# Serving MoE experts four per iteration, in tiles whose column groups hold different experts

## The chip, the cores and the metric

One core of a Trainium2 chip runs the whole program. Times are device microseconds from one launch; the figure compared is the median of several runs. One execution was also taken by the hardware profiler, and everything read from "the trace" is of that one. The engines are TensorE (PE, with its weight loads as PEld), VectorE (DVE), ScalarE (ACT), GpSimd (POOL) and SyncE (SP, which here only issues DMAs).

## The reference: what is computed

One inference step of a hybrid decoder layer, in fp32, for 512 prompt tokens and 8 x 4 decode tokens, 544 together, D = 1024. Attention with caches, a short convolution and the projections come first (about 40% of the time here, and not touched by the change). Then comes a mixture of experts: 64 experts, each with gate and up matrices 1024 x 256 and a down matrix 256 x 1024, of which a router picks 8 per token, and one shared expert:

```
scores = sigmoid(xt @ w_router); sel = scores + b_router
...                                   # top 4 of 8 groups, then top 8 experts
w = scores[eidx] / sum * 2.5;  gates = one_hot(eidx) * w
a = einsum('nd,edf->nef', xc, w_gate_e)
b = einsum('nd,edf->nef', xc, w_up_e)
hc = silu(a) * b * gc[..., None]
routed = einsum('nef,efd->nd', hc, w_down_e)
shared = (silu(xt @ w_gate_s) * (xt @ w_up_s)) @ w_down_s
x = x + g2 * (routed + shared)
```

544 tokens times 8 make 4352 pairs of a token and an expert, 68 to an expert on the average. The kernel computes only these pairs, in fp32.

## The kernel before

The program is one block with a stream of instructions for each engine, written by hand in order; semaphores tie the streams together. Nothing reorders them. SBUF is one tensor `mem`, so every buffer in it shows as "mem" in the profile, and the eight PSUM banks are `pb0` to `pb7`.

Routing happens on the chip. DVE finds the chosen experts of each token (mask `r_m`). `ranks()` on PE multiplies this mask with a triangle and with ones (L1290, L1293), which gives each token's rank within its expert and each expert's count. DVE turns the counts into tiles: an expert with n tokens gets ceil(n / 128) tiles of 128 slots, the tiles of all experts stand in one list, and their number over 2 is the trip count. The normalized rows h2 and the gates lie in DRAM (`h2_d`, h_d in the profile), the result is summed in `y_d`, into which the shared expert's output is written first.

The expert loop runs `groups` times over two tiles (ET = 2), whose buffers alternate. For a tile t of one expert e:

- `one_hot` (DVE, L1726) compares each token's place with the 128 slots; `slots` (PE, L1338) multiplies it with token numbers, `rows` (DVE, L1733 to L1736) makes row indices, empty slots pointing at dummy rows. This is for tile t + 2.
- `gather` (POOL, L721) fetches the tokens' rows from DRAM by an indirect DMA.
- `x_turn` (PE, helper line L982) transposes 128 x 1024 into `xT` over pb4 and pb5, which ACT (L957) and DVE (L1744) copy out.
- gate and up (L1367): the weights are the stationary operand, 128 x 128, and the tokens of `xT` the moving one, 128 wide: 32 matmuls into pb0 and pb1. ACT takes silu (L968), DVE multiplies (L1769) into `he`.
- down (L1379): `he` is stationary, the weights move, 512 wide: 4 matmuls into pb2 and pb3. ACT (L974) and DVE (L1774) scale by the gate and copy out.
- the scatter (POOL, L740) adds the 128 rows to `y_d` by an indirect DMA that accumulates. Each waits for the one before, since two may hit the same token.
- SP loads 1 MB each of gate, up (L575) and down weights (L578) as soon as PE has finished with the buffer: there are two sets.

A matmul in fp32 shows as two records of the PE, each with a weight load: two passes. A matmul whose output has 32 or 64 partitions uses a group of 32 or 64 of the array's columns, given by where the output starts in PSUM. The kernel before does that at several places away from the loop: `quarters` (L1063) puts the 32 sample rows' matmuls on four groups of 32 in turn, and L1183 and L1186 write 64 partitions.

Of the kernel before, what the change touches and what calls it, by code (L numbers as in the profile page):

```python
# [18 lines left out]
BF16 = mybir.dt.bfloat16  # L19
# [50 lines left out]
ET = 2  # L70
MAXT = NE + NTOK * 8 // P + ET

# [15 lines left out]
for _name, _w in (("ident", P), ("flip", P), ("iota", P), ("upper", P), ("ones", P), ("smask", SW), ("negt", P), ("slot", 16),  # L88
                  ("tri8", 64), ("dummy", 1), ("negdummy", 1), ("iotacol", 1), ("each", P + NS)):
    CST[_name] = (_off, _w)  # L90
    _off += _w
# [3 lines left out]
def constants():  # L95
# [22 lines left out]
    put("negt", np.broadcast_to(-P * i, (P, P)))  # L118
# [129 lines left out]
def build(nc, a, out):  # L248
# [19 lines left out]
    with ExitStack() as ctx:  # L268
# [72 lines left out]
        def const(name, parts=P, w=None):  # L341
# [36 lines left out]
        zero = at(m_mod, ET * HROW)  # L378
        g2 = [at(m_kn, D), at(m_att + 2 * D, D)]

        xg = [at(m_mod + HROW * i, HROW) for i in range(ET)]
        xT = [at(m_att + D * i, KD, P) for i in range(ET)]
        yo = [at(m_cv + D * i, D) for i in range(ET)]
        sge = [at(m_cv + 2 * D + FE * i, 2, P) for i in range(ET)]
        he = [at(m_cv + 2 * D + 2 * FE + FE * i, 2, P) for i in range(ET)]
        oneh = [at(m_kn + D + RW * i, RW).bitcast(BF16).rearrange("p (k n) -> p k n", k=TILES) for i in range(ET)]
        m_gu, m_dn = (m_hT, m_smp), (m_ring, m_smp + 4 * D)
# [4 lines left out]
        ecol = tensor(1)  # L392
        fcnt = tensor(1, parts=1)
        fpair = r_t8[0:1, 0:P]
        slotb = tensor(8).bitcast(BF16)
        ix = [tensor(1).bitcast(I32) for _ in range(ET)]
        ixs = [tensor(1).bitcast(I32) for _ in range(ET)]
        imt = tensor(3)
# [8 lines left out]
        s_cT, s_smallT = sem("s_cT"), sem("s_smallT")  # L407
        s_bmm, s_bev, s_bvw, s_tsmm, s_ts = sem("s_bmm"), sem("s_bev"), sem("s_bvw"), sem("s_tsmm"), sem("s_ts")
# [15 lines left out]
        s_sco, s_snew, s_snT, s_sS, s_smx, s_sex, s_sP, s_sPTp, s_sPT, s_spv, s_sO = (sem(n) for n in (  # L424
            "s_sco", "s_snew", "s_snT", "s_sS", "s_smx", "s_sex", "s_sP", "s_sPTp", "s_sPT", "s_spv", "s_sO"))
        s_csx, s_csT, s_cso, s_conv = sem("s_csx"), sem("s_csT"), sem("s_cso"), sem("s_conv")
# [11 lines left out]
        s_lg, s_rz, s_sc, s_su, s_sg, s_hs, s_sd_, s_ysh, s_M, s_G, s_gw, s_rank, s_ecol, s_eT, s_meta = (  # L438
            sem(n) for n in ("s_lg", "s_rz", "s_sc", "s_su", "s_sg", "s_hs", "s_sd_", "s_ysh", "s_M", "s_G", "s_gw",
                             "s_rank", "s_ecol", "s_eT", "s_meta"))  # L440
# [4 lines left out]
        s_oneh, s_im, s_ix, s_tp, s_xa, s_xd, s_gc, s_upg, s_up, s_si, s_he, s_dn, s_ya, s_yd, s_ixs, s_sca = (  # L445
            sem(n) for n in ("s_oneh", "s_im", "s_ix", "s_tp", "s_xa", "s_xd", "s_gc", "s_upg", "s_up", "s_si", "s_he",
                             "s_dn", "s_ya", "s_yd", "s_ixs", "s_sca"))
        s_ga = [sem(f"s_ga{i}") for i in range(ET)]
        s_wgu = [sem(f"s_wgu{i}") for i in range(ET)]
        s_wdn = [sem(f"s_wdn{i}") for i in range(ET)]  # L450
# [66 lines left out]
        def _(eng):  # L517
# [50 lines left out]

            eng.wait_ge(s_meta, 1)
            groups = eng.value_load(meta[0:1, P:P + 1], min_val=1, max_val=P // ET - 1)  # L570

            def weights(s, e, i):
                eng.wait_ge(s_up, ET * i + s + 1)
                for q, name in ((0, "w_gate_e"), (1, "w_up_e")):
                    eng.dma_start(wgu[s][:, q], a[name][0, bass.ds(e, 1)].rearrange("e (p k) f -> p (e k) f", p=P)  # L575
                                  ).then_inc(s_wgu[s], 16)
                eng.wait_ge(s_dn, 2 * (ET * i + s + 1))
                eng.dma_start(wdn[s], a["w_down_e"][0, bass.ds(e, 1)].rearrange("e (k p) n -> p (e k) n", p=P)  # L578
                              ).then_inc(s_wdn[s], 16)
            eng.wait_ge(s_su, 4)  # L580
            for s in range(ET):
                if s:
                    eng.wait_ge(s_ysh, 2 * TILES - 2)
                weights(s, eng.value_load(meta[0:1, s:s + 1], min_val=0, max_val=NE - 1), 0)
            with eng.Fori(1, groups) as i:
                for s in range(ET):
                    weights(s, eng.value_load(meta[0:1, bass.ds(ET * i + s, 1)], min_val=0, max_val=NE - 1), i)
            for s in range(ET):
                eng.wait_ge(s_wdn[s], 16 * groups)

# [3 lines left out]
            for s in range(ET):  # L594
                eng.wait_ge(s_wgu[s], 32 * groups)
# [9 lines left out]
        def _(eng):  # L605
# [90 lines left out]
            eng.dma_start(h2_d[NTOK:TR, :], zero[:, 0:HROW]).then_inc(s_zw, 16)  # L696
# [3 lines left out]
            for s in range(2):  # L700
                for dst, src in bcast(g2[s], 5, s == 1):
                    eng.dma_start(dst, src).then_inc(s_g2, 16)
# [5 lines left out]
            eng.wait_ge(s_meta, 1)  # L708
            groups = eng.value_load(meta[0:1, P:P + 1], min_val=1, max_val=P // ET - 1)

            gathers, added = eng.alloc_register("gathers"), eng.alloc_register("added")
            eng.reg_mov(gathers, 1)
# [1095 lines left out]
```

## Time and profile before

| | us |
|---|---|
| median of 3 runs | 1417.46 (1413.55 to 1418.98) |
| the profiled execution | 1412.75 |
| its span, first to last instruction | 1410.3 |
| PE busy | 1291.8 (92%) |
| DVE / ACT / POOL busy | 567.0 / 227.7 / 252.6 |
| expert loop, first gate matmul to last down | 610.8 to 1384.4 |

DMA moved 381.66 MB in the execution. The chain that ended last is PE for 79% of the span, L1367 33% and L1379 15%. A PE that is shown busy is a model: matmuls overlap, and the mean length of one contains the time for its operands to arrive. The time from the start of one to the start of the next is what it costs in a row of equals.

### The profile page before, as it was taken

The numbers are of one execution on the slowest core, as the hardware profiler recorded it, in microseconds if no ns is written. First come the engines' busy times: TensorE is split into PE (matmuls) and PEld (weight loads), VectorE is DVE, ScalarE is ACT, GpSimd is POOL, SyncE is SP. The second block draws the span as 40 slices with busy tenths as digits, with TensorE's granted clock in tenths as the row PEclk, the third lists the DMA queues.
The fourth block names the chain that finished last, engine by engine and source line by source line (L and its number), as shares of the span: only waits on it lengthen the run. The fifth ranks groups of instructions, "written<-read, shape, count | busy, mean of one in ns | idle before, by whom it ended". The sixth has DMA issues, their size and how long they took to land.

```text
span 1410.3 us, 23178 instructions
## 1 busy us (share of the span) xinstructions
PE 1291.8 (92%) x8215; PEld 951.9 (67%) x8215; DVE 567.0 (40%) x1468; ACT 227.7 (16%) x466; POOL 252.6 (18%) x272
## 2 busy tenths in 40 slices
PE   6899786789999979999999999999999999999992
PEld 1455443345677556568888888888888888888882
DVE  3445674432446355323333333333333333333334
ACT  1421110000333022021111111111111111111110
POOL 1001122112120200012222222222222222212221
PEclk9999898899899998999999999999999999999996
DMA  9865676645762931389999999999999999999985
GB/s 299 282 190 199 192 259 239 181 138 175 251 189 91 348 126 64 110 293 338 341 339 336 345 339 337 346 330 341 336 345 341 342 332 345 348 330 332 323 277 156
DMA packets 115166, 381.66 MB, mean 271 GB/s; under 512 B 15030, under 2 KB 54475, under 8 KB 97680
## 3 DMA queue, kind: packets, MB, share of 16 engines
q1 hardware_dynamic: 77816, 262.86, 50.5%
q0 software_dynamic: 29680, 86.18, 24.9%
q10 hardware_dynamic: 7636, 32.17, 6.5%
q8 instruction: 22, 0.36, 0.1%
q14 instruction: 12, 0.09, 0.0%
HBM read 354.65 MB, written 72.70 MB: 303 GB/s over the span
## 4 chain that ended last, share of the span: by engine, by line
PE 79%; DMA 11%; DVE 5%; SPq 2%; issue 2%; ACT 1%; ACTq 0%; DVEq 0%; POOLq 0%
PE pb L1367 33%; PE pb L1379 15%; DMA mem<-in_w_ada 8%; PE pb L1095 7%; PE pb L982 5%; PE pb L1249 3%; DMA mem<-in_w_up_e 2%; PE pb L1099 2%; PE pb L1005 2%; PE pb L1227 2%; PE pb L1308 2%; SPq L543 1%; PE pb L1327 1%; PE pb L1170 1%; PE pb L1183 1%
## 5 line engine op out<-in xcount | busy, mean ns | idle before, releaser
L1367 PEld LDWEIGHTS pb<-mem 128*128 128x128 f32 x4224 | 481.3, 192 | 35.3 <-issue 28.5
L1367 PE MATMUL pb<-mem 128*128 128x128 f32 x4224 | 482.9, 276 | 2.1 <-DMA mem<-in_w_up_e 1.2
L1379 PE MATMUL pb<-mem 128*128 128x512 f32 x528 | 239.9, 597 | 0.0
L1379 PEld LDWEIGHTS pb<-mem 128*128 128x128 f32 x528 | 95.3, 190 | 96.6 <-issue 94.5
L721 POOL DMA_INDIRECT mem<-h_d,mem x68 | 70.4, 1035 | 475.4 <-DVE mem L1736 253.1
L1769 DVE TENSOR_TENSOR mem<-pb,mem 128x256 f32<-128x256 f32 x66 | 28.0, 425 | 301.6 <-PE pb L1367 301.6
L740 POOL DMA_INDIRECT y_d<-mem x66 | 104.3, 1580 | 207.2 <-DVE mem L1774 169.6
L1095 PE MATMUL pb<-mem 128*128 128x384 f32 x384 | 135.6, 510 | 0.0
L982 PE MATMUL pb<-mem 128*128 128x128 f32 (+3 forms) x677 | 98.8, 289 | 29.8 <-DVE mem L1397 11.1
L1095 PEld LDWEIGHTS pb<-mem 128*128 128x128 f32 x384 | 74.7, 200 | 56.8 <-issue 13.7
L1774 DVE TENSOR_SCALAR mem<-pb,mem 128x512 f32<-128x512 f32 x66 | 49.6, 751 | 152.5 <-PE pb L1379 152.5
L1726 DVE TENSOR_SCALAR mem<-mem 128x128 bf16<-128x128 f32 x340 | 95.9, 357 | 35.3 <-issue 35.3
L982 PEld LDWEIGHTS pb<-mem 128*128 128x128 f32 (+3 forms) x677 | 78.0, 150 | 39.8 <-issue 24.0
L957 ACT ACTIVATE mem<-pb 128x512 f32<-128x512 f32 x67 | 40.0, 597 | 250.3 <-PE pb L982 250.3
L1005 PE MATMUL pb<-mem 128*9 128x256 f32 x384 | 36.2, 512 | 48.2 <-DMA mem<-in_w_ada 48.2
L968 ACT ACTIVATE mem<-pb 128x256 f32<-128x256 f32 x66 | 25.3, 383 | 307.7 <-PE pb L1367 301.5
L974 ACT ACTIVATE mem<-pb,mem 128x512 f32<-128x512 f32 x66 | 45.3, 687 | 106.0 <-PE pb L1379 106.0
L1249 PE MATMUL pb<-mem 128*128 128x384 f32 (+1 forms) x192 | 55.9, 452 | 0.0
L1005 PEld LDWEIGHTS pb<-mem 128*9 128x9 f32 x384 | 9.6, 104 | 66.9 <-DMA mem<-in_w_ada 51.0
L1744 DVE COPY mem<-pb 128x512 f32<-128x512 f32 x67 | 46.4, 692 | 15.1 <-PE pb L982 13.5
L1249 PEld LDWEIGHTS pb<-mem 128*128 128x128 f32 x192 | 36.3, 190 | 19.6 <-issue 1.2
L1411 DVE TENSOR_TENSOR mem<-pb,mem 9x256 f32<-9x256 f32 x24 | 9.8, 410 | 90.0 <-PE pb L1005 90.0
(224 smaller groups left out, 1064.1 us busy)
## 6 DMA issues: line engine op xcount, KB each, us to landing
mem<-in_w_gate_e SPq DMA_DIRECT2D x66, 1024.0 KB, 7.1
mem<-in_w_up_e SPq DMA_DIRECT2D x66, 1024.0 KB, 13.3
mem<-in_w_down_e SPq DMA_DIRECT2D x66, 1024.0 KB, 13.2
mem<-in_w_ada SPq DMA_DIRECT2D x24, 1024.0 KB
mem<-in_w_in SPq DMA_DIRECT2D x8, 1536.0 KB
mem<-new_d POOLq DMA_DIRECT2D x16, 512.0 KB, 6.6
out<-in_cache_k_w ACTq DMA_DIRECT2D x8, 1020.0 KB, 7.5
out<-in_cache_v_w ACTq DMA_DIRECT2D x8, 1020.0 KB, 20.9
```

The source lines that it names most:

```text
L721: eng.indirect_dma_start(out=xg[s][:], out_offset=None, in_=h2_d, in_offset=bass.IndirectOffsetOnAxis(ap=ix[s][:, 0:1], axis=0), bounds_ch ...
L740: eng.indirect_dma_start(out=y_d, out_offset=bass.IndirectOffsetOnAxis(ap=ixs[s][:, 0:1], axis=0), in_=yo[s][:], in_offset=None, compute_o ...
L974: eng.activation(yo[s][:, 0:512], pb[2][:, :], ACT.Copy, scale=gcol[s]).then_inc(s_ya, 1)
L982: return eng.transpose(dst, src, ident[0:parts, 0:parts])
L1005: mm = eng.matmul(pb[4 + i % 2][q:q + 1 + B, 0:ADA_W], lhsT=cT[:, 9 * k:9 * k + 9], rhs=w[:, k, :], start=(k < 4), stop=(k >= KD - 4))
L1095: mm = eng.matmul(pb[z % 2][0:nt(tt), 0:PJ_W], lhsT=hT[:, k, tok(tt)], rhs=w[:, k, :], start=(k == 0), stop=(k == KD - 1))
L1249: mm = eng.matmul(pb[u % 2][0:nt(tt), 0:WO_W[o]], lhsT=catT[:, k, tok(tt)], rhs=w[:, k, :], start=(k == 0), stop=(k == KD - 1))
L1367: mm = eng.matmul(pb[q][:, P * f:P * (f + 1)], lhsT=wgu[s][:, q, k, P * f:P * (f + 1)], rhs=xT[s][:, k, :], start=(k == 0), stop=(k == KD ...
L1379: mm = eng.matmul(pb[2 + half][:, :], lhsT=he[s][:, f, :], rhs=wdn[s][:, f, 512 * half:512 * half + 512], start=(f == 0), stop=(f == 1))
L1726: last = eng.tensor_scalar(oneh[s][:, k, :], const("iota"), r_pos[:, bass.ds(e + NE * k, 1)], const("negt")[:, bass.ds(t, 1)], ALU.subtrac ...
L1744: eng.tensor_copy(xT[s][:, 4:8, :], pb[5][:, :].rearrange("p (k n) -> p k n", k=4)).then_inc(s_xd, 1)
L1774: eng.tensor_scalar(yo[s][:, 512:D], pb[3][:, :], gcol[s], None, ALU.mult).then_inc(s_yd, 1)
```

## The change

Experts are ranked by load on the chip (most tokens first), and the ranking is cut into four quarters of 16, the roles 0 to 3. An iteration i serves the i-th expert of each quarter. Its slots have fixed sizes: role 0 has 160, role 1 has 96, roles 2 and 3 have 64 each, which makes three tiles of 128:

- tile 0: 128 slots of role 0
- tile 1: 96 slots of role 1 (as a group of 64 columns and one of 32) and 32 more of role 0
- tile 2: 64 of role 2 and 64 of role 3

What exceeds an expert's slots is cut into units of 64 that are served in further iterations. The operands of gate and up change places: the tokens are stationary, and gate and up weights together the moving operand, 512 wide. So the gated rows `hh` come out with tokens on partitions; the gate is applied there by DVE, and PE transposes them (`h_turn`) for down. Weight buffers are one per role (3 MB each); down weights are loaded as 8 KB runs per partition, before as two of 4 KB. A scatter is made for each part of one expert, five per iteration, and each still waits for the one before. Ahead of the loop the ranking takes other small matmuls (on a bf16 mask) and DVE steps; three tiles are gathered and transposed before the loop begins, and the first weight loads are issued earlier.

```diff
-ET = 2
-MAXT = NE + NTOK * 8 // P + ET
+ET = 3
+ROLES = 4
+QUART = NE // ROLES
+CAPS = (160, 96, 64, 64)
+UNIT = 64
+ITERS = 2 * QUART
...
+BLOCKS = (((0, 0, 128),), ((1, 0, 64), (1, 64, 96), (0, 96, 128)), ((2, 0, 64), (3, 64, 128)))
+
+PARTS = (((0, 0, 128, 0),), ((1, 0, 96, 1), (0, 96, 128, 3)), ((2, 0, 64, 2), (3, 64, 128, 4)))
...
             with eng.Fori(1, groups) as i:
-                for s in range(ET):
-                    weights(s, eng.value_load(meta[0:1, bass.ds(ET * i + s, 1)], min_val=0, max_val=NE - 1), i)
+                own = [expert(c, i) for c in range(ROLES)]
+                eng.wait_ge(s_gu, 3 * i - 1)
+                load_gu(0, own[0])
+                load_gu(1, own[1])
+                eng.wait_ge(s_dn, 6 * i - 2)
+                load_dn(0, own[0])
+                load_dn(1, own[1])
+                eng.wait_ge(s_gu, 3 * i)
+                load_gu(2, own[2])
+                load_gu(3, own[3])
+                eng.wait_ge(s_dn, 6 * i)
+                load_dn(2, own[2])
+                load_dn(3, own[3])
...
+                def add_tile(t):
+                    eng.wait_ge(s_ya, 3 * i + t + 2)
+                    eng.wait_ge(s_yd, 3 * i + t + 2)
+                    for c, lo, hi, col in PARTS[t]:
+                        eng.wait_ge(s_sca, added)
+                        eng.reg_add(added, added, 16)
+                        scatter(t, lo, hi, col)
+                eng.wait_ge(s_ixs, 5 * i + 5)
+                add_tile(0)
+                add_tile(1)
...
+                add_tile(2)
...
+                gate(0)
+                h_evac(0)
+                gate(1)
+                eng.wait_ge(s_ixs, 5 * i + 5)
+                h_evac(1)
...
                 for k in range(TILES):
+                    to = pb[k // 4][0:NE, P * (k % 4):P * (k % 4 + 1)]
                     for j in range(k + 1):
-                        eng.matmul(pb[3][:, NE * k:NE * (k + 1)], lhsT=upper if j == k else ones,
-                                   rhs=r_m[:, NE * j:NE * (j + 1)], start=(j == 0), stop=(j == k))
...
+                        mm = eng.matmul(to, lhsT=r_mb[:, NE * j:NE * (j + 1)], rhs=upperb if j == k else onesb,
+                                        start=(j == 0), stop=(j == k))
...
-                    for q in range(2):
-                        for f in range(2):
-                            for k in range(KD):
-                                mm = eng.matmul(pb[q][:, P * f:P * (f + 1)], lhsT=wgu[s][:, q, k, P * f:P * (f + 1)],
-                                                rhs=xT[s][:, k, :], start=(k == 0), stop=(k == KD - 1))
...
+                def gate_up(t, ks):
+                    for k in ks:
+                        for c, lo, hi in BLOCKS[t]:
+                            mm = eng.matmul(pb[t % 2][lo:hi, :].rearrange("p (q f) -> p q f", q=2),
+                                            lhsT=xT[t][:, k, lo:hi], rhs=wgu[c][:, :, k, :],
+                                            start=(k == 0), stop=(k == KD - 1))
...
+                def down(t, half):
+                    eng.wait_ge((s_ya, s_yd)[half], 3 * i + t + 1)
+                    for f in range(2):
+                        for c, lo, hi in BLOCKS[t]:
+                            mm = eng.matmul(pb[2 + half][lo:hi, :], lhsT=he[t][:, f, lo:hi],
+                                            rhs=wdn[c][:, f, 512 * half:512 * half + 512], start=(f == 0), stop=(f == 1))
+                    mm.then_inc(s_dn, 1)
+
+                eng.wait_ge(s_w0, 32 * i + 32)
+                x_ready(0)
+                gate_up(0, range(KD))
+                eng.wait_ge(s_w1, 32 * i + 32)
+                x_ready(1)
+                gate_up(1, range(0, 4))
+                h_turn(0)
+                gate_up(1, range(4, KD))
...
+                down(0, 0)
+                eng.wait_ge(s_ix, i + 2)
+                h_turn(1)
+                down(0, 1)
...
+                down(1, 0)
+                down(1, 1)
...
+                gate_up(2, range(KD))
...
+                h_turn(2)
+                slots(i + 2)
...
+                down(2, 0)
+                down(2, 1)
```

The order of PE before, for one tile (half an iteration); `pb<-mem 128x512` means 128 columns of the array and a moving operand of 512:

```order
L1367 MATMUL pb0<-mem 128x128 x16
L1367 MATMUL pb1<-mem 128x128 x16
L1336 REGISTER_ALU
L1338 MATMUL pb6<-mem 128x3 x5
L1352 ISA
L982 MATMUL pb4<-mem 128x128 x4
L982 MATMUL pb5<-mem 128x128 x4
L1379 MATMUL pb2<-mem 128x512 x2
L1379 MATMUL pb3<-mem 128x512 x2
```

All its matmuls use the whole array. Now PE in tile 1, the second half of its gate and up (L1475 is `gate_up`, L1495 `down`, L1067 the transposes):

```order
L1067 MATMUL pb6<-mem 128x128 x2
L1475 MATMUL pb1<-mem 64x512
L1475 MATMUL pb1<-mem 32x512 x2
L1475 MATMUL pb1<-mem 64x512
L1475 MATMUL pb1<-mem 32x512 x2
L1475 MATMUL pb1<-mem 64x512
L1475 MATMUL pb1<-mem 32x512 x2
L1475 MATMUL pb1<-mem 64x512
L1475 MATMUL pb1<-mem 32x512 x2
L1495 MATMUL pb2<-mem 128x512 x2
```

Each k step is now one matmul of 64 columns and two of 32, three in place of the one that tile 0 has. And PE from tile 2 to the end of an iteration:

```order
L1475 MATMUL pb0<-mem 64x512 x16
L1458 ISA
L1067 MATMUL pb4<-mem 128x128 x4
L1067 MATMUL pb5<-mem 128x128 x4
L1521 REGISTER_ALU
L1067 MATMUL pb4<-mem 128x128 x4
L1067 MATMUL pb5<-mem 128x128 x4
L1521 REGISTER_ALU
L1067 MATMUL pb4<-mem 128x128 x4
L1067 MATMUL pb5<-mem 128x128 x4
```

The transposes of the next iteration's three tiles now follow one another over the same two banks; before, one tile's stood between gate/up and down of another.

## Rows read from the trace of the kernel before

**Rows 1.** Page: engines, busy us (share of the span) and instructions.

```profile
PE 1291.8 (92%) x8215; PEld 951.9 (67%) x8215; DVE 567.0 (40%) x1468; ACT 227.7 (16%) x466; POOL 252.6 (18%) x272
```

**Rows 2.** Window: us, busy PE, PEld, DVE, ACT, POOL, PEclk, DMA share, GB/s.

```profile
700.00:1283.00 583.00, 582.80 (x4245) 484.53 (x4245) 198.73 (x650) 83.36 (x150) 130.81 (x100) 1.00 1.01 339
```

**Rows 3.** Chain of waits in the loop: start us, length us, engine, line, count.

```profile
903.62 7.14 PE pb L1367 x64
911.80 3.44 PE pb L1379 x8
...
926.95 7.14 PE pb L1367 x64
```

**Rows 4.** Groups of instructions, 700 to 1283 us: busy us, mean ns | idle before.

```profile
L1367 PE MATMUL pb<-mem 128*128 128x128 f32 x3195 | 365.2, 275 | 0.2 <-DMA mem<-in_w_up_e 0.2
```

**Rows 5.** DMA queues, 700 to 1283 us: packets, MB, share of 16 engines.

```profile
q1 hardware_dynamic: 27950, 157.07, 70.2%
q0 software_dynamic: 14391, 40.49, 31.0%
```

**Rows 6.** Timeline of PE, 503.5 to 508 us: start, us, line, rows*columns, moving operand.

```profile
503.60 1.07 PE L1063 MATMUL pb<-mem 128*32 128x256 f32 x16
504.60 3.72 PE L1249 MATMUL pb<-mem 128*128 128x256 f32 x16
```

**Rows 7.** Timeline of PE, 436 to 447 us, at changes of shape.

```profile
444.47 0.60 PE L1173 MATMUL pb<-mem 64*128 64x128 f32 x4
445.00 1.09 PE L1183 MATMUL pb<-mem 128*64 128x128 f32 x8
445.93 0.60 PE L1186 MATMUL pb<-mem 128*64 128x128 f32 x4
446.46 0.61 PE L1156 MATMUL pb<-mem 128*128 128x8 f32 x4
```

**Rows 8.** The same, 367.5 to 370.5 us: 64 columns, then 32.

```profile
368.66 0.60 PE L1186 MATMUL pb<-mem 128*64 128x128 f32 x4
369.19 0.50 PE L982 MATMUL pb<-mem 128*32 128x128 f32 x3
```

**Rows 9.** Line L1186: duration ns, min/median/max.

```profile
L1186 PE MATMUL pb<-mem x64: 272/273/273, 368.7 to 457.0; 128*64 128x128 f32 x64
```

**Rows 10.** Timeline of PE, one tile between gate/up and down.

```profile
910.60 0.27 PE L1338 MATMUL pb<-mem 128*128 128x3 bf16 x5
910.73 1.07 PE L982 MATMUL pb<-mem 128*128 128x128 f32 x8
911.64 3.60 PE L1379 MATMUL pb<-mem 128*128 128x512 f32 x8
```

**Rows 11.** Groups of the whole span: the copy of transposed tokens on DVE.

```profile
L1744 DVE COPY mem<-pb 128x512 f32<-128x512 f32 x67 | 46.4, 692 | 15.1 <-PE pb L982 13.5
```

**Rows 12.** Line L740 (scatter), 700 to 1283 us: landing.

```profile
DMA to landing us min/median/max: 9.2/9.9/10.6
```

**Rows 13.** Line L740, 1380 to 1400 us: the last scatter.

```profile
DMA to landing us min/median/max: 6.2/6.2/6.2
```

**Rows 14.** Line L721 (gather), 700 to 1283 us.

```profile
L721 POOL DMA_INDIRECT mem<-h_d,mem x50: 1032/1036/1039, 702.7 to 1275.0; - x50
```

**Rows 15.** Timeline of PE ahead of the loop: rank matmuls, then the shared expert.

```profile
564.81 3.53 PE L1290 MATMUL pb<-mem 128*128 128x64 f32 x30 [1.03 <-DVE mem L1685]
568.18 1.28 PE L1293 MATMUL pb<-mem 128*128 128x64 f32 x10
569.30 1.08 PE L1308 MATMUL pb<-mem 128*128 128x512 f32 x2
```

**Rows 16.** Chain of waits: the first tile of the loop.

```profile
610.78 7.40 PE pb L1367 x64
```

**Rows 17.** Timeline of all engines, 1379 to 1394 us: the last down and scatter.

```profile
1380.78 3.60 PE L1379 MATMUL pb<-mem 128*128 128x512 f32 x8
...
1386.01 1.57 POOL L740 DMA_INDIRECT y_d<-mem  x1 [3.11 <-issue]
```

More of the change, by code:

```diff
@@ L87 @@
 _off = 0
-for _name, _w in (("ident", P), ("flip", P), ("iota", P), ("upper", P), ("ones", P), ("smask", SW), ("negt", P), ("slot", 16),
-                  ("tri8", 64), ("dummy", 1), ("negdummy", 1), ("iotacol", 1), ("each", P + NS)):
+for _name, _w in (("ident", P), ("flip", P), ("iota", P), ("upper", P), ("ones", P), ("smask", SW), ("slot", 16),
+                  ("tri8", 64), ("dummy", 1), ("negdummy", 1), ("iotacol", 1), ("each", P + NS),
+                  ("place", CAPS[0]), ("unit", NE)):
     CST[_name] = (_off, _w)
@@ L580, in _, with expert @@
[L580 to L589 removed]
+            def expert(c, i):
+                at_ = bass.ds(ITERS * c + i, 1) if not isinstance(i, int) else slice(ITERS * c, ITERS * c + 1)
+                return eng.value_load(meta[0:1, at_], min_val=0, max_val=NE - 1)
@@ new lines, in _ @@
+            first = [expert(c, 0) for c in range(ROLES)]
+            load_gu(0, first[0])
+            load_gu(1, first[1])
+            load_dn(0, first[0])
+            eng.wait_ge(s_zw, 16)
+            eng.wait_ge(s_sca, 16)
+            load_dn(1, first[1])
+            eng.wait_ge(s_su, 4)
+            load_gu(2, first[2])
+            load_dn(2, first[2])
+            load_dn(3, first[3])
+            eng.wait_ge(s_sd_, 2 * TILES)
+            load_gu(3, first[3])
+            eng.wait_ge(s_meta, 2)
@@ new lines, in scatter @@
+            def scatter(t, lo, hi, col):
+                eng.indirect_dma_start(out=y_d, out_offset=bass.IndirectOffsetOnAxis(ap=ixs[0:hi - lo, col:col + 1], axis=0),
+                                       in_=yo[t][lo:hi, :], in_offset=None, compute_op=ALU.add).then_inc(s_sca, 16)
+            eng.wait_ge(s_ix, 1)
+            for t in range(ET):
+                gather(t)
+            eng.wait_ge(s_ix, 2)
+            for t in range(ET):
+                eng.wait_ge(s_tp, 2 * t + 2)
+                eng.wait_ge(s_gc, t + 1)
+                gather(t)
@@ L745, in _ @@
+            eng.wait_ge(s_sca, 80 * groups + 16)
+            for t in range(ET):
+                eng.wait_ge(s_ga[t], 16 * groups + 32)
             eng.nop().then_inc(s_all, 1)
@@ L1313, in _ @@
                     mm.then_inc(s_su, 1)
-            for s in range(ET):
-                eng.nop().then_inc(s_up, 1)
-                eng.nop().then_inc(s_dn, 1)
-                eng.nop().then_inc(s_dn, 1)
+            eng.wait_ge(s_pick, 2)
+            eng.matmul(pb[2][0:NE, 0:1], lhsT=upper[0:NE, 0:NE], rhs=e_units, start=True, stop=True)
+            eng.matmul(pb[2][0:1, 1:2], lhsT=ones[0:NE, 0:1], rhs=e_units, start=True, stop=True
+                       ).then_inc(s_route, 1)
             ring_in(n_d)
@@ L1635, in _ @@
             eng.wait_ge(s_vout, 16 * (DIL * G + 1))
-            link(eng.memset(r_m, 0.0))
+            link(eng.memset(r_mb, 0.0))
+            eng.tensor_copy(onesb, const("ones"))
+            link(eng.scalar_tensor_tensor(out=upperb, in0=const("ident"), scalar=-FAR, in1=const("upper"), op0=ALU.mult,
+                                          op1=ALU.add))
             eng.memset(r_sc, 0.0).then_inc(s_rz, 1)
@@ L1730, in rows @@
[L1730 to L1736 removed]
+            iota = const("iota", parts=NE)
@@ L1778, in _ @@
+                y_evac(0)
+                y_evac(1)
+                gated(2)
+                for t in range(ET):
+                    x_evac(t, i + 1)
+                keep_rows(i + 1)
+                rows(i + 2)
+                y_evac(2)
             eng.wait_ge(s_g2, 16 * (T + 1))
```

506 lines of the change are left out of this document (292 added, 214 removed).

## The prediction

> **What bounds the kernel now.** I read the page first: PE is busy 92% of the span [rows 1]. The windows then split the run: from 700 to 1283 us PE is busy for all of the time at a granted clock of 1.00, DVE a third of it, ACT and POOL less, while the DMA share is 1.01 at 339 GB/s [rows 2]. So in the expert loop two resources are full at once. The chain says which of them ends last: it goes from PE to PE, 7.14 us of gate and up, 1.04 of slots and transposes, 3.44 of down, and two tiles further it stands at the same place 23.33 us later, 11.66 a tile [rows 3]. Weights are hardly waited for there [rows 4]. The loop runs from 610.8 to 1384.4 us [rows 16, 17], 773.6 us for 66 tiles.
>
> The DMA side of it: in those 583 us, 50 tiles long, the weight queue's packets took 70.2% of 16 engines and the software queue's (gathers and scatters) 31.0% [rows 5]. Per tile that is 8.2 us and 3.6 us, 11.8 in all against a period of 11.66. The transfers would be the bound if PE got only slightly faster.
>
> **What the change makes of the loop.** The loads of the 64 experts, worked out from the reference's router on its inputs, run from 134 tokens down to 22; two are above 128, hence 66 tiles before. Ranked, no expert is above its capacity of 160, 96 or 64, so there is no overflow, and the new loop makes 16 iterations of 3 tiles: 48 tiles for 64 experts. This is also the first thing to check: 16 scatters of each of five kinds.
>
> Weights are now the moving operand, 512 wide. One pass of 512 columns costs 0.43 us (8 passes of L1379 in 3.44 us) [rows 3]; the records hold two passes for each fp32 matmul. Tile 0 has 8 gate/up and 4 down matmuls of full width: 24 passes. Tile 2 has twice as many, each 64 columns wide, for two experts. Rows of before show that matmuls on different column groups run together: 16 passes of 256 on four groups of 32 are busy for 1.07 us, 16 of the same length in full width for 3.72 [rows 6]. No row has two groups of 64 at once; I take it that they pair likewise (bounds: nothing shared, 10.3 us more per iteration; all shared, nothing more), since four groups did. So tile 2 is again 24 pass times.
>
> Tile 1 decides. Its matmuls go 64 wide, 32, 32, and so on, 12 times per iteration. The rows on a change of shape [rows 7 to 9]: four passes of L1186, 64 wide, start at 445.93 and the next, full-width, ones at 446.46, 0.53 us later. Inside the group a pass takes (0.60 - 0.27) / 3 = 0.11, so 0.09 us are left over. The same 0.53 stands between L1173 (64 rows) and L1183 (128 rows), and between L1186 (64 columns) and L982 (32 columns) at 368.66. From L1183 to L1186, which have one shape, nothing is left over: eight passes in 0.93, about 0.05 of it at the start of the group. So each change of width lets the array run empty and costs 0.09 us, and some 0.05 us to fill, 64 to 32 included. Every pair of rows with a change uses columns that overlap, so the trace doesn't prove it for 64 columns beside 32 others. I take it, because a mere overlap (L1183 to L1186) costs nothing: it is the width that costs. Then the 64-wide matmul and the two 32-wide ones of tile 1 can't run together; the two narrow ones can. Tile 1 takes 48 pass times and 24 changes.
>
> On this the Trainium skill has a rule, in "TensorEngine Tiling (Array Packing)", Tiling Modes, Key Properties: changing the tiling mode, and not just the tile, drains TensorE. Its neighbour in the same list, that tiles operate independently, speaks the other way if it holds across widths, and is the first rival's rule. The trace agrees with the first in the 0.09 us, and with the second only inside one width.
>
> PE's sum for one iteration, in us:
> - 24 + 48 + 24 passes at 0.43: 41.3
> - 24 changes in tile 1 at 0.14 to 0.15: 3.5
> - some 8 other changes (into and out of transposes and between tiles), 0.09 each plus up to 0.11 of fill: 1.2
> - 24 x transposes and 6 new ones of the gated rows, 0.91 for 8 as from 910.73 to 911.64 [rows 10]: 3.4
> - 15 slot sums, 5 in 0.13 [rows 10]: 0.4
> - waits: transposes of tiles 1 and 2 for pb4 and pb5, each one copy of 0.69 [rows 11] and a release, 1.7; the last h evacuation, 0.5 (estimated from the same kind of copy)
>
> That is 52.0, against 4.125 tiles of 11.66 = 48.1 before. Sixteen make 832 us, 58 more than 773.6.
>
> What lies beside PE in this time. DMA: four experts take 4 x 8.2 = 32.8 us of weight time; the software queue moves 272 gathered rows of 4.35 KB and 384 scattered of 4 KB, 2.76 MB instead of 0.81 MB a tile [rows 5]: 12.3 us by bytes, between 10.8 (all cost in the scatter) and 14.9 (all in the gather). Together 44 to 45, possibly 2 less, since down weights come as 8 KB pieces; under 52. Each weight buffer is single, but is asked for again at least 30 us before its next use, so PE should wait for none. DVE's and ACT's copies keep their durations (0.4 to 0.75 each) and sum to under 16 us an iteration.
>
> **Before and after the loop.** The rank matmuls, 30 and 10 fp32 passes over 4.5 us up to the next L1308 [rows 15], become 25 bf16 ones of some 0.03 to 0.05 (5 in 0.13 to 0.27) [rows 10]: 3.3 us less. The places matmuls add 20 passes of 0.11, 2.3 us, and the loop now needs three transposed tiles, not one: 2 x (0.91 + 0.85) = 3.5 us. Earlier weight loads gain nothing here, as PE comes to the loop later than they land. Net +2.5, between 0 and +10 (three gathers in series, 1.04 of POOL each [rows 14], must hide under the shared expert's last matmuls).
>
> At the end the last scatter took 6.2 us from issue to landing, 1.6 of it POOL's own [rows 13, 17]; now two of half the rows go one after the other. With the other 4.6 halved or not at all, they take 7.8 to 12.4; I take 9.2: +3.
>
> Sum: 58 + 2.5 + 3 = +63.5 on the profiled execution's own 1412.75 us (span 1410.3): 1476. The median of the runs shown is 4.7 us above that execution, so I give 1478, between.
>
> **Rivals.**
>
> A, widths mix freely. If the array serves 64 columns and the 32s beside them at once, tile 1 is 24 passes without changes, PE needs 52.0 - 10.3 - 3.5 = 38.2, and DMA becomes the bound at 44. The first iteration's weights are loaded ahead; the next load starts about 14 us into the loop (627), 15 iterations of 44 end at 1287, some 9 us of PE (the rest of tile 2) and a tail of 29 (26 from 1384.4 to the span's end, and the 3 above) follow: 1325, and 1328 with the 2.5 us that the execution has around its span. For: the groups of rows 6 and the overlap in all change rows. Against: 0.09 us at 64 to 32 [rows 8]. Chance 0.20.
>
> B, two groups of 64 don't pair either: 24 passes more, 62.3 an iteration, 1641. For: no row shows such a pair. Against: four groups of 32 do. Chance 0.04.
>
> C, the scatters' chain. Each waits for the one before; one of 128 rows took 9.9 us to land under a full DMA [rows 12]. Five at this price, with 3 us of gathers and the releases between, make 55 an iteration, above PE's 52: 1525. It decides from about 9.2 us per scatter on. Against: they have 96, 32, 64 and 64 rows, and an idle DMA lands 128 rows in 6.2 [rows 13]. Chance 0.05. ScalarE's second h evacuation waits for the iteration before's last scatter and is the place to see it.
>
> D, the narrow matmuls wait only in part (the drain hides behind the next weights, or only one of the two changes of a k step costs): 42 to 48 an iteration, 1345 to 1415. Chance 0.05.
>
> **How the numbers follow.** The forecast, slower by mixed widths, has 0.66; its own range is 1445 to 1510 (0.09 to 0.20 per change, -2 to +10 ahead of the loop). A fifth of the chance lies at 1328, so a range that holds 8 in 10 must reach there: 1300 to 1510, which leaves out B, most of C and the far ends. Half a per cent, 7 us, is about what a measurement of this kernel tells from none. Faster by more: A and most of D, 0.25. Within it: the upper end of D, 0.03. Slower by more: the forecast, B and C, 0.72.
>
> **What would show it.** In the new trace: loop iterations of about 52 us (right), about 44 with PE waiting for weights (A). Of the L1475 matmuls of 64 and 32 columns: starts of a 64 and the 32s after it at least 0.9 us apart confirm the drain, starts within 0.02 us refute it. Tile 2's eight k steps should take about 6.9 us. The DMA share should fall to 0.85 from 1.01 in the loop. If ACT's h evacuation idles on the scatter for more than a few us an iteration, C has its part. The prediction is wrong as a whole if tile 1 takes the same time as tile 0.

## The result and the profile after

The changed kernel took 1471.61 us, median of 4 runs (1470.82 to 1475.84), beside 1416.45 (1413.55 to 1418.98) of the kernel before on the same chip: ratio 1.0396, 95% interval 1.0367 to 1.0426, slower. The forecast was 1478. The profiled execution took 1470.82 us, its span 1468.6. Of the kernels below one (half weights, one chain) had one slow execution, over 1.5% above its fastest, which is left out of its median.

Page and windows of the kernel after, columns as in [rows 1, 2, 5]; the queues are those of 700 to 1300 us:

```profile
PE 1315.8 (90%) x5677; PEld 561.9 (38%) x5677; DVE 475.8 (32%) x1076; ACT 211.7 (14%) x464; POOL 262.3 (18%) x275
...
700.00:1300.00 600.00, 578.08 (x2224) 182.86 (x2222) 122.53 (x329) 67.50 (x140) 130.74 (x95) 1.00 0.83 300
...
q1 hardware_dynamic: 20293, 147.73, 60.5%
q0 software_dynamic: 10672, 32.38, 22.9%
```

PE is still busy for nearly all of the loop (578.1 of 600 us, before 582.8 of 583), at the same granted clock, but the DMA share fell from 1.01 [rows 2] to 0.83 and the rate from 339 to 300 GB/s. So of the two resources that were full, only PE nearly still is. It has fewer records (5677, before 8215) and takes longer for them.

The loop's first and last PE rows (in brackets the idle time before a row and what ended it) and, between them, the chain of one iteration (start us, length us, what):

```profile
614.65 15.66 PE L1475 MATMUL pb<-mem 128*128 128x512 f32 x38
1433.34 3.65 PE L1495 MATMUL pb<-mem 128*64 128x512 f32 x16 [0.16 <-issue]
```

```profile
907.48 7.02 PE pb L1475 x32
914.50 0.60 PE pb L1067 x4
...
920.05 3.65 PE pb L1495 x16
923.71 15.00 PE pb L1475 x40
938.71 0.37 PE pb L1067 x2
939.08 7.94 PE pb L1475 x24
947.02 1.91 PE pb L1495 x4
948.93 0.22 PE pb L1067 x2
949.15 9.66 PE pb L1495 x28
958.81 1.43 PE pb L1475 x5
```

The loop takes 1436.99 - 614.65 = 822.3 us for 16 iterations. From 907.48 to 958.81, one iteration, are 51.33 us, every one of the chain's pieces on PE or in a short wait for ScalarE's copy of transposed tokens. The three kinds of tile are seen apart. Tile 2 (two groups of 64) needs 7.02 for gate and up and 3.65 for down. The piece of 15.00 is tile 0's gate and up (16 records) and the first four k steps of tile 1 (24 records); the other four k steps are the piece of 7.94, that is 1.985 us a step, where tile 2 has 0.88. Tile 1 takes 15.9 us for gate and up, more than twice tile 2, with as many multiplications. Of the piece of 9.66 the first four records are still tile 0's down (1.91 as for the four before them); the other 24, some 7.8 us, are tile 1's.

### The profile page after: what moved, and what is told of

The parts are those of the page before. It is cut to its first block, busy times and chain, and to the rows that moved or that the text cites. A ratio compares the mean times of both kernels' runs of the same rounds, so it can differ in the third digit from the quotient of the medians.

```text
span 1468.6 us, 16280 instructions
## 1 busy us (share of the span) xinstructions
PE 1315.8 (90%) x5677; PEld 561.9 (38%) x5677; DVE 475.8 (32%) x1076; ACT 211.7 (14%) x464; POOL 262.3 (18%) x275
## 4 chain that ended last, share of the span: by engine, by line
PE 78%; DMA 9%; DVE 5%; issue 4%; ACT 2%; SPq 2%; POOL 0%; DVEq 0%; POOLq 0%; ACTq 0%
PE pb L1475 33%; PE pb L1495 16%; DMA mem<-in_w_ada 7%; PE pb L1180 6%; PE pb L1067 4%; PE pb L1334 3%; PE pb L1184 2%; PE pb L1412 2%; PE pb L1090 2%; PE pb L1312 1%; SPq L576 1%; ACT mem L1025 1%; PE pb L1255 1%; PE pb L1268 1%; PE pb L1431 1%
## 5 line engine op out<-in xcount | busy, mean ns | idle before, releaser
L1475 PE MATMUL pb<-mem 128*64 128x512 f32 (+2 forms) x1536 | 483.7, 603 | 0.0
L1475 PEld LDWEIGHTS pb<-mem 128*64 128x64 f32 (+2 forms) x1536 | 126.1, 136 | 343.0 <-issue 343.0
L1495 PE MATMUL pb<-mem 128*64 128x512 f32 (+2 forms) x768 | 247.4, 604 | 2.6 <-issue 2.6
L769 POOL DMA_INDIRECT y_d<-mem x80 | 115.7, 1446 | 586.1 <-DMA y_d<-mem 367.0
L1964 DVE SCALAR_TENSOR_TENSOR mem<-pb,mem 128x256 f32<-128x256 f32 x48 | 32.2, 671 | 428.0 <-ACT mem L1038 358.1
L1067 PE MATMUL pb<-mem 128*128 128x128 f32 (+3 forms) x644 | 96.4, 287 | 60.1 <-ACT mem L1025 26.6
L1495 PEld LDWEIGHTS pb<-mem 128*64 128x64 f32 (+2 forms) x768 | 63.4, 135 | 161.2 <-issue 161.2
L1067 PEld LDWEIGHTS pb<-mem 128*128 128x128 f32 (+3 forms) x644 | 74.0, 148 | 111.8 <-issue 60.5
L1180 PEld LDWEIGHTS pb<-mem 128*128 128x128 f32 x384 | 74.2, 198 | 55.9 <-issue 12.3
L1970 DVE COPY mem<-pb 128x512 f32<-128x512 f32 x48 | 33.2, 692 | 174.6 <-PE pb L1495 174.6
L1038 ACT ACTIVATE mem<-pb 128x256 f32<-128x256 f32 x48 | 18.4, 384 | 418.3 <-PE pb L1475 418.3
L1047 ACT ACTIVATE mem<-pb 128x512 f32<-128x512 f32 x48 | 28.6, 595 | 109.5 <-PE pb L1495 109.5
L1907 DVE TENSOR_TENSOR mem<-mem 128x320 bf16<-128x320 f32 (+3 forms) x90 | 43.7, 552 | 1.2 <-DMA y_d<-mem 1.0
L1334 PEld LDWEIGHTS pb<-mem 128*128 128x128 f32 x192 | 36.2, 190 | 19.7 <-issue 1.2
L1184 PE MATMUL pb<-mem 128*128 128x512 f32 x96 | 43.5, 607 | 0.0
L1935 DVE COPY mem<-pb 128x512 f32<-128x512 f32 x51 | 35.3, 692 | 24.0 <-PE pb L1067 24.0
L1042 ACT ACTIVATE mem<-pb 128x256 f32<-128x256 f32 x48 | 18.4, 384 | 156.5 <-PE pb L1067 155.6
```

What stands on the lines that cost most here:

```text
L769: eng.indirect_dma_start(out=y_d, out_offset=bass.IndirectOffsetOnAxis(ap=ixs[0:hi - lo, col:col + 1], axis=0), in_=yo[t][lo:hi, :], in_of ...
L1067: return eng.transpose(dst, src, ident[0:parts, 0:parts])
L1180: mm = eng.matmul(pb[z % 2][0:nt(tt), 0:PJ_W], lhsT=hT[:, k, tok(tt)], rhs=w[:, k, :], start=(k == 0), stop=(k == KD - 1))
L1184: eng.matmul(pb[z % 2][:, :], lhsT=w[:, k, P * j:P * (j + 1)], rhs=hT[:, k, 0:SEQ], start=(k == 0), stop=(k == KD - 1))
L1334: mm = eng.matmul(pb[u % 2][0:nt(tt), 0:WO_W[o]], lhsT=catT[:, k, tok(tt)], rhs=w[:, k, :], start=(k == 0), stop=(k == KD - 1))
L1475: mm = eng.matmul(pb[t % 2][lo:hi, :].rearrange("p (q f) -> p q f", q=2), lhsT=xT[t][:, k, lo:hi], rhs=wgu[c][:, :, k, :], start=(k == 0), ...
```

## The experiments

Each was timed beside the kernel before. Not all ran on the same chip, so ratios to before compare better than times. "An iteration" is the time from the loop's first gate matmul to its last down, divided by 16.

**Grouped widths.** The k step of tile 1 is served 64 columns first for all k, then the 32s; the same matmuls (`gate_up_width(True)` is all k steps of the 64-column block, `False` all of the two others), about five changes of width where there were 24.

```diff
-                gate_up(1, range(0, 4))
+                gate_up_width(True)
                 h_turn(0)
-                gate_up(1, range(4, KD))
+                gate_up_width(False)
...
-                    for f in range(2):
-                        for c, lo, hi in BLOCKS[t]:
+                    for width in ((64, 32) if t == 1 else (0,)):
+                        for f in range(2):
+                            for c, lo, hi in BLOCKS[t]:
```

> The changed kernel, same matmuls and widths, but in tile 1 all 64-wide ones of gate and up first (k 0 to 7), then all 32-wide ones, and in down 64s ahead of 32s within each half. Changes of width in tile 1 fall from 24 an iteration to about 5. Theory: nothing more is shared, so 48 pass times stay and only about 19 changes of 0.14 us go: 2.7 us an iteration, 43 us in all, 1428 us. Rival R1 (number of matmuls): 1471. Rival R3 (the 0.14 us are not a drain, but the narrow matmuls' wait for their own weights): 1471, as the weight loads are the same.

Measured: 1435.64 us (1426.24 to 1442.88), ratio to before 1.0126 (1.0041 to 1.0212), where the changed kernel has 1.0396. Both rivals, at 1471, are refuted. Its PE timeline (start, us, line, rows*columns, moving operand, count):

```profile
815.17 7.13 PE L1475 MATMUL pb<-mem 128*128 128x512 f32 x16
822.24 7.08 PE L1485 MATMUL pb<-mem 128*64 128x512 f32 x16
...
829.62 7.06 PE L1485 MATMUL pb<-mem 128*32 128x512 f32 x32
```

Tile 1's gate and up now takes 7.08 + 7.06 = 14.14 us, not 15.9: some 0.11 us for each of the 16 changes gone. Over the iteration, 51.4 - 48.9 = 2.5 us for 19 changes, 0.13 each. The 36 us won are 2.4% of the time (2.6% by the ratios), and 7.6 less than expected: the loop became 39.5 us shorter (782.9 for 822.3), not 43, and it begins 4.9 us later in this execution (619.55 for 614.65), which the edit doesn't touch. What is left is the larger part: the 64-column block has the array for itself for 7.08 us, as long as a full tile.

**All 32.** The 64-column block of tile 1 becomes two of 32 on the same slots and weights, so the tile has one width.

```diff
-BLOCKS = (((0, 0, 128),), ((1, 0, 64), (1, 64, 96), (0, 96, 128)), ((2, 0, 64), (3, 64, 128)))
+BLOCKS = (((0, 0, 128),), ((1, 0, 32), (1, 32, 64), (1, 64, 96), (0, 96, 128)), ((2, 0, 64), (3, 64, 128)))
```

> The changed kernel, with role 1's 64-column block of tile 1 cut into two of 32, so that every matmul of tile 1 is 32 columns wide and there are more of them (4 instead of 3 in a k step). Theory (a change of width drains the array, and different widths don't share it): tile 1's eight k steps of gate and up fall from 15.9 us to about 7, PE needs 51.3 - 10.3 - 3.4 = 37.6 us an iteration, and DMA becomes the bound at 42.6 (its share of 0.83 in an iteration of 51.33) to 45: 1330 to 1370 us. Rival R1 (narrow matmuls cost by their number, not by their widths): 16 more passes of 0.43 in gate and up, so 1471 or more. Rival R2 (the chain of five scatters or the weight loads set the iteration, PE only fills it): 1471, unchanged, with PE idle.

Measured: 1418.19 us (1411.92 to 1424.77, 10 runs), ratio to before 1.0009 (0.9975 to 1.0042). The tile does what was expected, the time does not (1330 to 1370 was expected). PE, then the chain of waits, of this kernel:

```profile
905.00 10.70 PE L1475 MATMUL pb<-mem 128*128 128x512 f32 x48
915.63 0.44 PE L1067 MATMUL pb<-mem 128*128 128x128 f32 x2
916.00 3.64 PE L1475 MATMUL pb<-mem 128*32 128x512 f32 x32
...
932.65 6.27 PE L1495 MATMUL pb<-mem 128*32 128x512 f32 x32 [9.15 <-ACT mem L1047]
```

```profile
907.73 1.28 POOL mem L764
...
909.31 11.82 DMA y_d<-mem
...
921.92 8.83 DMA y_d<-mem
930.85 0.19 DVE mem L1980 x2
...
932.65 6.31 PE pb L1495 x32
938.98 0.70 DVE mem L1970
...
940.61 8.31 DMA y_d<-mem
...
949.69 7.30 DMA y_d<-mem
...
957.80 1.28 POOL mem L764
```

Half of tile 1's gate and up is 3.64 us, where it was 7.94: in one width, four groups run together. R1 is refuted. R2 is wrong in its time but names, with the chain of scatters, what comes next. PE now stands still for 9.15 us in the iteration, waiting through ScalarE (L1047) and DVE's copies of the target rows (L1980) for the scatters. The chain is 77% scatters between 700 and 1200 us, 45 of them at a mean of 8.5 us. The waits of the loop (engine, line, released by: us in total, times, longest us), of this kernel and then of the changed one, show whom it reaches:

```profile
POOL y_d L769 <- DMA y_d<-mem: 253.0, 32, 11.7
...
ACT mem L1042 <- DVE mem L1980: 126.7, 12, 11.5
```

```profile
POOL y_d L769 <- DMA y_d<-mem: 285.3, 35, 10.4
...
ACT mem L1042 <- PE pb L1067: 114.9, 23, 7.9
```

POOL waits for scatters in both; but ScalarE's h evacuation (L1042), which had waited for PE alone, now waits for the scatters. Five of them, POOL's last gather and the releases and steps between make the 47.9 us an iteration now takes: some 13 us of PE work were taken out of each iteration (7.3 + 3.6 us where tile 1 had 15.9 + 7.8; the 3.6 of down where PE hasn't waited long before it), and 3.5 arrived.

**Tile 1 as 64 and 64.** A third geometry; the last 32 slots of role 1 are multiplied with role 0's weights, so the result is another, the work the same.

```diff
+BLOCKS = (((0, 0, 128),), ((1, 0, 64), (0, 64, 128)), ((2, 0, 64), (3, 64, 128)))
```

> The changed kernel, with tile 1 as two blocks of 64 columns (role 1's first 64 slots, then 64 columns with role 0's weights); the 32 slots of role 1 between are computed with role 0's weights, so part of the result is another. Theory: one width in the tile, so about the same as four blocks of 32, within 1%: 1330 to 1370 us. If it is faster than the four-block version by more than 1%, the number of matmuls counts too (R1 in part). Rival R2: 1471.

Measured: 1404.21 us (1398.42 to 1414.65, 10 runs), ratio 0.991 (0.9876 to 0.9943), an iteration of 47.0 us. The time expected, 1330 to 1370, is missed for the same reason as above. Again tile 1 is fast and PE waits for L1047. 16 records take 3.65 us here and 32 took 3.64, so PE's time doesn't go by the number of matmuls. Why the kernel is 1% faster than the all-32 kernel is open; the scatters on its chain take 8.2 us on average, 8.5 there.

**Two accumulators.** The all-32 kernel with a second tensor in DRAM to add into, each with a chain of its own.

```diff
-                        eng.wait_ge(s_sca, added)
-                        eng.reg_add(added, added, 16)
-                        scatter(t, lo, hi, col)
+                        dst, sem_, reg = (y2_d, s_scb, added2) if c in (1, 3) else (y_d, s_sca, added)
+                        eng.wait_ge(sem_, reg)
+                        eng.reg_add(reg, reg, 16)
+                        scatter(t, lo, hi, col, dst, sem_)
...
-                eng.wait_ge(s_sca, 80 * i + 16)
+                eng.wait_ge(s_sca, 48 * i + 16)
+                eng.wait_ge(s_scb, 32 * i + 16 * ZB)
```

> Tile 1 all in 32-wide groups (as in the first experiment, 1418), and the expert outputs are added into two accumulators in DRAM instead of one: tile 0's, tile 1's last quarter and the third role's slots into y_d, the second and fourth role's into y2_d, each with its own serial chain of scatters (3 and 2 per iteration), summed at the end. Theory (with 32-wide groups throughout the matrix array needs some 41 us per iteration, and what holds the iteration at 49 is the single chain of five scatters with the gather between them): the chain goes from about 48 to under 30 us per iteration, the loop is then held by the transfers (44 us per iteration), TensorE no longer waits 9 us for ScalarE's L1047, and the time is 1345 to 1365 us with 5 to 8 us of it for zeroing and reading the second accumulator. Rival: the 49 us are set by the transfers themselves (share 0.90, each scatter slow only because it waits behind weights): then two chains give the same 1410 to 1425 or more.

Measured: 1317.37 us (1309.92 to 1319.32), ratio 0.9296 (0.9269 to 0.9322); 41.3 us an iteration. The rival is refuted; the theory's range begins 28 us too high, because its floor of 44 us for the transfers was. From 700 to 1200 us the DMA share is 1.00, but at 368 GB/s where [rows 2] had 339.

One accumulator can't simply do without its waits. The Trainium skill says in "DMA: Bandwidth & Descriptors", Rules for kernel authors, that an accumulating DMA reads its destination and writes it later with nothing held in between, so that another's addition can be lost. No run here shows that; it is why the chain was split by destination.

**The same in the changed kernel**, with its mixed widths.

> The changed kernel with the same two accumulators, its tile 1 in 64- and 32-wide groups by turns as it is. Theory (TensorE sets the 51.3 us per iteration and the scatters are hidden behind it): the loop stays at 51.3 us and the time at 1471 plus 3 to 8 us for the second accumulator. Rival (the scatter chain holds the changed kernel too): it becomes faster by 10 us or more.

Measured: 1475.04 us (1470.72 to 1480.35), ratio to before 1.0416 (1.0383 to 1.0448). The slot sums, which come once in an iteration, show its length:

```profile
864.72 0.52 PE L1453 MATMUL pb<-mem 128*128 128x3 bf16 x15
916.05 0.52 PE L1453 MATMUL pb<-mem 128*128 128x3 bf16 x15
```

51.33 us lie between them, as without the second accumulator, so in the changed kernel the scatters are hidden. The same edit is worth 100 us where PE is fast enough, and nothing where it isn't.

**Four scatters.** The all-32 kernel without the fourth role's share of the sum.

```diff
                     for c, lo, hi, col in PARTS[t]:
+                        if c == 3:
+                            continue
```

> The first experiment's kernel (tile 1 all in 32-wide groups, 1418) with the fourth role's results left out of the sum: four scatters in a row per iteration instead of five, nothing else changed. Theory (the chain of scatters holds the iteration at 49): it falls by one scatter of 7 to 8 us until the transfers hold it at 43 to 45, so 1335 to 1360. Rival (bandwidth holds it): one scatter is 0.26 MB of 13 MB, the loop falls by 2% at most, 1400 to 1418.

Measured: 1286.42 us (1280.18 to 1289.76), ratio 0.9081 (0.9055 to 0.9106); 40.0 us an iteration, 7.9 less. One link of the chain is worth its whole length, and the chain still holds the iteration: 48 scatters, of 8.7 us on average, are 83% of it from 700 to 1200 us. The range expected was too high by the same floor of 43 to 45 us: here the transfers run at 375 GB/s and share 1.00 and fit into 40. Windows of the two (columns as in [rows 2]; first with two accumulators, then with four scatters):

```profile
900.00:1000.00 100.00, 91.29 (x520) 35.23 (x516) 25.43 (x67) 12.92 (x27) 28.49 (x21) 0.98 1.01 379
```

```profile
900.00:1000.00 100.00, 91.28 (x549) 34.87 (x549) 24.23 (x65) 14.17 (x30) 23.03 (x18) 1.00 1.00 376
```

**Target rows copied late.** The two-accumulator kernel; tile 2's target rows are copied behind y of tile 1, so that PE's down of tile 1 no longer hangs on tile 2's scatters of the iteration before. The first pair of waits is for the scatters of tiles 0 and 1, the second for all (the first counter now starts 16 higher, so its line is the same and waits for one scatter less).

```diff
                 eng.wait_ge(s_sca, 48 * i + 16)
-                eng.wait_ge(s_scb, 32 * i + 16 * ZB)
+                eng.wait_ge(s_scb, 32 * i + 16 * ZB - 16)
...
+                places((0, 1))
                 y_evac(0)
                 y_evac(1)
+                eng.wait_ge(s_sca, 48 * i + 32)
+                eng.wait_ge(s_scb, 32 * i + 16 * ZB)
+                places((2,))
```

> The kernel with two accumulators (1317) in which VectorE no longer waits for all scatters of the iteration before ahead of the five copies of the target rows: the three copies of tiles 0 and 1 wait only until the scatters of those tiles have landed, the two of tile 2 come after y of tile 1 is evacuated. Theory (the wait of L1994 for the last scatters is what still delays ScalarE's h evacuation and by it TensorE's down projections, 2 to 5 us in some iterations of 41.6 us): the iteration falls to 39 to 40.5 us and the time to 1285 to 1302. Rival (the transfers, at a share of 1.00, hold the iteration): 1312 to 1322, and TensorE waits elsewhere, for weights.

Measured: 1301.11 us (1297.88 to 1304.65, 6 runs), ratio to before 0.9184 (0.9148 to 0.922), the fastest version that computes everything: 40.3 us an iteration, in the theory's range. Part of the rival is also true: PE now waits for weights, as this row of its timeline shows, and from 700 to 1200 us the loads of w_up are 75% of the chain.

```profile
878.72 8.79 PE L1491 MATMUL pb<-mem 128*64 128x512 f32 x32 [2.90 <-DMA mem<-in_w_up_e]
```

**Half weights, one chain.** The all-32 kernel, whose loads in the loop bring half of each matrix.

```diff
-                load_gu(0, own[0])
+                half_gu(0, own[0])
...
+                    eng.dma_start(wgu[c][:, q, 0:KD // 2], ...
```

> The first experiment's kernel (tile 1 all in 32-wide groups, one chain of five scatters, 49.0 us per iteration) in which every load of weights inside the loop brings only the first half of each expert's matrices (6.3 MB instead of 12.6 per iteration); the products use what the buffers held before for the other half. Theory (a scatter lands in 7 to 12 us because its packets stand beside the weights' in the DMA engines; the last ones of the kernel, with nothing beside them, took 4.7 to 4.9): the scatters land in 5 to 6.5 us, the chain is 30 to 38 us, and TensorE with its waits sets the iteration at 39 to 42, so 1275 to 1315. Rival (a scatter's time is its own, of its rows and its read-add-write): 49 us per iteration as before, 1405 to 1420.

Measured: 1311.87 us (1300.41 to 1317.69, 3 runs), ratio 0.9238 (0.9164 to 0.9311), 41.1 us an iteration; at the theory's upper end, and the rival is refuted. The scatters that are left on the chain (30 between 700 and 1200 us) took 7.4 us on average against 8.5. But they aren't the same mix of scatters as before, so this isn't what the traffic costs one of them; the next experiment, which has like beside like, shows 1 to 8 us. The iterations aren't alike: four take 46 to 48 us, one 42 and ten 38 to 40, and the chain is only 44% scatters. What shortened the others isn't separated: shorter scatters, or the earlier weights.

**Half weights, late copies.** The same loads in the 1301 us kernel.

> The kernel with two accumulators and the target rows of tile 2 copied late (1301), in which every load of weights inside the loop brings only the first half of each expert's matrices, the products using what the buffers held before for the other half. Theory (in that kernel the transfers alone hold the iteration at some 40.8 us: TensorE waited for w_up and the share was 1.01): TensorE is the bound now, with some 36.7 us of work and 2 us of waits for the evacuations of x, so 38.5 to 39.5 us per iteration and 1263 to 1282. Rival (a wait among the engines or the scatters holds it, as in the one-chain kernel whose half loads brought 41.7 us per iteration): 1290 to 1302.

Measured: 1266.39 us (1261.66 to 1268.39), ratio 0.8929 (0.8894 to 0.8963), 38.2 us an iteration, every one alike. PE is busy for 476.3 of 500 us, at a share of 0.82:

```profile
700.00:1200.00 500.00, 476.29 (x2777) 187.43 (x2775) 134.91 (x364) 75.19 (x156) 144.54 (x107) 1.00 0.82 235
```

So in the 1301 us kernel the transfers cost 40.3 - 38.2 = 2.1 us per iteration, averaged over the loop, and PE's own need with unmixed widths, its short waits for the copies of x included, is 38.2.

For three kinds of scatter both traces have the time to landing. Tile 0's, in the 1301 us kernel and in this one (one instruction each; POOL's part in ns, then us from issue to landing):

```profile
L779 POOL DMA_INDIRECT y_d<-mem x1: 1563/1563/1563, 792.1 to 792.1; - x1
...
DMA to landing us min/median/max: 10.1/10.1/10.1
```

```profile
L788 POOL DMA_INDIRECT y_d<-mem x1: 1563/1563/1563, 793.1 to 793.1; - x1
...
DMA to landing us min/median/max: 6.3/6.3/6.3
```

In the same iterations tile 1's last 32 rows took 6.5 and 5.4 us, and tile 2's first 64 took 14.4 and 6.4. So with half of the weights a scatter is 1 to 8 us shorter here. The 5 to 6.5 us that the experiment before expected is what these three take, while tile 1's first 96 rows took 8.5, with no time to compare in the 1301 us kernel.

## Why the prediction was right

**Mixed widths.** The step on which the forecast turned was whether a 64-column matmul runs beside 32-column ones on other columns. It does not: forecast 48 pass times for tile 1, measured 7.08 us for the 64s and 7.06 for the 32s, one behind the other (grouped widths), and 3.64 us for half a tile in one width (all 32). The prediction's own sign is in the trace of the changed kernel too. The weight loads of one k step of tile 1 start with its matmuls:

```profile
939.01 0.19 PEld L1475 LDWEIGHTS pb<-mem 128*64 128x64 f32 x2 [0.17 <-issue]
940.01 0.14 PEld L1475 LDWEIGHTS pb<-mem 128*32 128x32 f32 x4 [0.81 <-issue]
940.99 0.19 PEld L1475 LDWEIGHTS pb<-mem 128*64 128x64 f32 x2 [0.84 <-issue]
```

The 32s start 1.00 us behind the 64 (at least 0.9 was named), and the next 64 0.98 us behind them. The argument from rows 7 to 9 held although no row of before had disjoint columns: what costs at a change is the width. The price was 0.14 to 0.15 a change, measured 0.11 to 0.13. Two 64-column groups pair (7.02 us for tile 2, forecast 6.9), so rival B falls too.

**The sum of an iteration.** Forecast 52.0, measured 51.33 (51.4 with the first). Passes and changes: 46.0 forecast; 51.33 less transposes, slot sums and waits (5.55 from 914.50 to 920.05, 0.37, 0.22) is 45.2. Transposes, sums and waits: 6.0 forecast, 6.1 measured. The transfers' packets took 0.83 x 51.33 = 42.6 us of it, forecast 44 to 45 (by its own bounds, 10.8 and 14.9, that was 43.6 to 47.7), and PE waited for no weights.

**Ahead of the loop and behind it.** The loop starts at 614.65, before 610.78: +3.9 against +2.5. Two rows of the timeline show that PE waits for the second and third gather, which the forecast had hidden under the shared expert:

```profile
610.62 1.06 PE L1067 MATMUL pb<-mem 128*128 128x128 f32 x8 [1.02 <-DMA mem<-h_d,mem]
613.18 1.68 PE L1067 MATMUL pb<-mem 128*128 128x128 f32 x8 [1.50 <-DMA mem<-h_d,mem]
```

The wait for the third is 1.50 where 0.85 was reckoned, and its transposes take 1.68 where 1.06 is usual, at a granted clock of 0.59 behind the two waits. The 1.4 us are within what this stretch varies by, though: in the experiments, which share it but for the second accumulator's zeros, the loop starts between 612 and 622 us.

Behind the last down 31.6 us pass, before 26: +5.6 against +3. The chain has the last three gathers, which fetch for an iteration that never comes, ahead of two scatters one behind the other:

```profile
1439.17 0.99 POOL mem L764
...
1440.47 4.68 DMA y_d<-mem
...
1445.93 4.85 DMA y_d<-mem
1451.02 2.32 DMA mem<-y_d
```

A scatter of 64 rows with nothing beside it costs 4.7 to 4.9 us, where [rows 13] had 6.2 for 128, both with POOL's own part: half the rows save much less than half. The two end 10.3 us behind the start of the first, where the forecast took 9.2. The larger part of the excess stands ahead of them: the first begins 3.5 us behind the last down, the one of before 1.6, because POOL has the gathers to issue; the forecast had no term for that. The sum: 822.3 - 773.6 = 48.7, + 3.9 + 5.6 = 58.2, and 1468.6 - 1410.3 = 58.3.

**Rival A, 1328, had its mechanism wrong and its bound too.** Its sum for PE without mixed widths, 38.2, is what half weights with late copies measured. But with one width throughout, which gives tile 1 the time that it assumed, the kernel takes 1418. It was worked out with the transfers as the next bound at 44 us; the next bound is the chain of scatters at 48. And the transfers' floor isn't 44: the packets' share times the period was taken as a cost that stays, but four scatters and all weights fit into 40.0 us, and all five, with late copies, into 40.3. The mean packet isn't fixed: from 700 to 1200 us one of the weight queue took 0.295 us in the all-32 kernel (65.7% of 16 engines for 17791 packets) and 0.282 with late copies (74.6%, 21187 packets). What sets it isn't shown, so a share times a period is an estimate and no floor.

**Rival C was dormant, not absent.** In the changed kernel POOL waits for scatters (285 us in 600), and ScalarE's h evacuation, named as the place to see it, waits for PE; two accumulators change nothing there. Its formula, five scatters and some 5.5 us of gather and releases, gives 48 with 8.5 a scatter, which is what the all-32 kernel takes. The forecast asked at which price C overtakes 52 us; it should also have asked what C is worth if PE gets fast, because that decides rival A.

**Slips in the working.** Rival D's 42 us an iteration give 1317 by the forecast's own sum; its 1345 is about what the transfers' bound of 44 gives, which it doesn't name. The chances also don't add up by rivals: slower by more, as the forecast, B and C, is 0.75 and not 0.72. Neither moves the forecast.

## What to carry to other kernels

When groups of columns hold different work, keep to one width within a stretch: splitting the 64-column block into two of 32 cost nothing and took 13 us of PE's work from each iteration. Read what stands second and third before expecting a gain: the same PE saving was worth 3.5 us an iteration with one accumulator and 11.1 with two and late copies. A serial chain that is hidden today has its own period; add its links up from the trace, then compare it with the period you hope for, not with the present one.

## What the runs showed besides

A long gap costs PE twice. In the all-32 kernel the 8 pass times of tile 1's down took 6.27 us behind a wait of 9.15, where the same ones behind a wait of 0.82 take 3.64 (two accumulators). The windows over them (us, busy PE, PEld, DVE, ACT, POOL, PEclk, DMA share, GB/s) show the granted clock, at the lower level, 1.2 GHz, for most of the first:

```profile
932.65:938.85 6.20, 6.20 (x33) 1.58 (x33) 0.00 (x0) 0.60 (x1) 1.58 (x1) 0.57 0.64 118
```

```profile
965.84:969.40 3.56, 3.56 (x32) 1.10 (x32) 0.00 (x0) 0.60 (x1) 1.56 (x1) 1.00 1.02 428
```

The cost doesn't go by the length of the gap. Twelve gaps of 1.2 to 2.6 us in the four-scatter kernel cost nothing (3.64 behind each). With late copies gaps of 2.60 and 2.90 cost 1.7 (8.78 and 8.79 where 7.09 is usual), and one of 2.94 cost nothing. Behind 3.8 to 4.4 us the same down took 5.16 to 6.60 (two accumulators), and behind 7.3 to 9.2 us 5.15 to 6.59 (all-32).

That the slow stretch stands on the all-32 kernel's chain doesn't make it part of the period. Tile 0's scatter runs beside it: it starts at 933.28 and the next at 940.61, 7.33 us later. In the iteration before, where the scatter itself is on the chain, these starts are at 884.33 and 891.70, 7.37 apart.
